# Four rotating homes for the second layer's weights, and a home for each output chunk, in a two-layer decoder kernel

**Profiler page.** How to read it: one execution, slowest core, us unless ns; L and a number is a source line. 1 busy time by engine, 2 the same in 40 slices (tenths; PEclk the granted TensorE clock), 3 DMA queues, 4 the chain that set the end, 5 groups by cost and what they waited for, 6 DMA issues and landing times.

```text
span 625.5 us, 7915 instructions; the slowest of 8 cores (608.6 to 625.5 us)
## 1 busy us (share of the span) xinstructions
PE 580.6 (93%) x3013; PEld 444.0 (71%) x3013; DVE 239.0 (38%) x707; ACT 179.2 (29%) x411; POOL 141.4 (23%) x197
## 2 busy tenths in 40 slices
PE   5999999999999999997999989999898987997896
PEld 3888878577877787885878878886564535775742
DVE  3322666011245555546522123224661342424431
ACT  2021532022226332483610000116122350244521
POOL 1111111002242142133301111111300456214420
PEclk9999999999999999997999999999889995997999
DMA  8765793463243146251224448658954856592343
GB/s 188 221 202 149 207 306 110 152 205 115 83 107 130 34 113 208 92 180 58 76 68 127 143 131 276 184 189 207 306 214 149 292 171 215 134 378 82 92 167 129
DMA packets 31400, 103.08 MB, mean 165 GB/s; under 512 B 5582, under 2 KB 8446, under 8 KB 28802
## 3 DMA queue, kind: packets, MB, share of 16 engines
q0 software_dynamic: 19728, 71.32, 36.7%
q1 hardware_dynamic: 11058, 30.21, 15.9%
q10 hardware_dynamic: 576, 1.05, 0.4%
HBM read 97.43 MB, written 5.12 MB: 164 GB/s over the span
## 4 chain that ended last, share of the span: by engine, by line
PE 78%; DMA 10%; DVE 4%; ACT 3%; another core or an unknown queue 2%; issue 1%; DVEq 1%; SPq 1%; ACTq 0%
PE ps L701 27%; PE ps L1407 9%; PE ps L798 7%; DMA ring<-in_weights 5%; PE ps L967 4%; PE ps L943 4%; DMA states<-in_mlC 3%; PE ps L737 2%; PE ps L729 2%; PE ps L1423 2%; PE ps L1008 2%; PE ps L660 2%; DMA xT<-in_xT 1%; PE ps L1043 1%
## 5 line engine op out<-in xcount | busy, mean ns | idle before, releaser
L701 PE MATMUL ps<-uT,ring 128*128 128x257 f32 x832 | 188.4, 381 | 2.4 <-ACT pt L1620 1.1
L701 PEld LDWEIGHTS ps<-uT,ring 128*128 128x128 f32 x832 | 155.6, 190 | 29.7 <-issue 6.0
L527 POOL DMA_DIRECT2D ring<-in_weights x105 | 57.1, 546 | 386.8 <-PE ps L701 208.1
L798 PE MATMUL ps<-wk,lat 128*128 128x260 f32 (+1 forms) x256 | 65.4, 408 | 3.4 <-ACT QR L1536 3.4
L1407 PE MATMUL ps<-pt,ring 128*128 128x257 f32 x256 | 57.7, 383 | 2.5 <-DMA ring<-in_weights 2.1
L798 PEld LDWEIGHTS ps<-wk,lat 128*128 128x128 f32 x256 | 50.8, 205 | 11.9 <-ACT QR L1536 3.6
L1407 PEld LDWEIGHTS ps<-pt,ring 128*128 128x128 f32 x256 | 47.9, 189 | 10.7 <-DMA ring<-in_weights 2.5
L581 POOL DMA_INDIRECT lat<-in_lat,lat_rows x32 | 31.4, 980 | 62.3 <-PE ps L798 29.5
L1495 ACT ACTIVATE scr<-ps,ones_and_eps 128x514 f32<-128x514 f32 (+5 forms) x16 | 11.7, 733 | 91.0 <-PE ps L709 46.8
L581 POOL DMA_INDIRECT lat<-in_latT,lat_rows x32 | 32.4, 1012 | 8.8 <-issue 8.8
L1606 ACT ACTIVATE pt<-ps 128x257 f32<-128x257 f32 x18 | 6.9, 383 | 89.7 <-PE ps L701 89.7
(11 more groups left out here) (500 smaller groups left out, 751.2 us busy)
## 6 DMA issues: line engine op xcount, KB each, us to landing
ring<-in_weights POOLq DMA_DIRECT2D x104, 512.0 KB
lat<-in_weights SPq DMA_DIRECT2D x8, 1024.0 KB, 6.8
pt<-in_weights POOLq DMA_DIRECT2D x6, 1024.0 KB, 11.6
lat<-in_weights SPq DMA_DIRECT2D x4, 576.0 KB, 4.7
lat<-in_memT SPq DMA_DIRECT2D x2, 1024.0 KB, 7.3
wsm<-in_wsm SPq DMA_DIRECT2D x2, 1024.0 KB
states<-gatescr SPq DMA_DIRECT2D x2, 1024.0 KB, 7.8
pt<-gatescr SPq DMA_DIRECT2D x4, 512.0 KB, 6.4
```

What stands on the lines that cost most here:

```text
L527: pool.dma_start(ring[:, at % 2, a * 1024:a * 1024 + wide], weights[:, a * 1024:a * 1024 + wide]).then_inc(slot_in[at % 2][a].sem, 16)
L701: last = mm(ps[:, bank, 0:T], w[:, k, :], u3[:, k, :], start=k == 0, stop=k == KT - 1)
L798: last = mm(ps[:, 2 * (j % KEY_SETS) + half, 0:260 - first], latT[:, j, c * P:(c + 1) * P], wk[:, 2 * c + half, first:260], start=c == 0, ...
```

**Old kernel.**

| what | value |
|---|---|
| median of 3 runs | 628.68 us (624.88 to 633.71) |
| profiled execution, its own time | 627.3 us |
| profiled execution, span of the slowest core | 625.5 us (cores 608.6 to 625.5) |
| TensorE (PE) busy | 580.6 us, 93% |
| VectorE (DVE) busy | 239.0 us, 38% |
| ScalarE (ACT) busy | 179.2 us, 29% |
| moved by DMA | 103.08 MB, mean 165 GB/s |

**Computes.**

```
for each of 2 layers:
  P = rms_norm(x) @ W_in                # 1024 x 5328, the largest product
  ya = ssd_scan(conv(P.xbc), P.dt)      * silu(z_a)
  yb = mlstm_scan(conv(P.xm), gates)    * silu(z_b), sigmoid(o)
  yc = mla(P.cq, cache pages [16 x 128] + P.ckv, rope)  * silu(z_c)
  yd = cross_attention(P.xq, mem_k, mem_v)              * silu(z_d)
  x = x + concat(ya, yb, yc, yd) @ W_out                # 2048 x 1024
y = rms_norm(x)
```

**Patch.** In layer 1 the input chunks and four of the output chunks go as one stream through four homes (`ring` 0 and 1, `xT`, and a part of the projection's space `pt`); the load into a home waits for the tile that was read from it four chunks before. The other output chunks (0, 5, 6, 7) have homes of their own. Between the half chunks GpSimd issues one gather each, in both layers. SyncE loads layer 1's states and memory cache after the decays of the own tokens are there, ahead of the recurrence. Two of the later tiles (28, 29) come earlier, the turn of the own tiles later, the memory values at page 8 instead of 6 and their turn at page 11 instead of 8, and VectorE turns the sample's rows before it gates the prompt. In layer 0 the first half of the last output tile comes one step later.

```diff
+HOMES = 4
+STREAM_IN = (*range(12), *range(17, 22), *range(12, 17))
+STREAM_OUT = range(R_OUT + 1, R_OUT + 5)
+STREAM = (*STREAM_IN, *STREAM_OUT)
+ML_AT, KR_AT, LAT_AT = 8, 8, 16
...
-TURN_AT, VALUES_AT, VALUES_TURN_AT = 4, 6, 8
+TURN_AT, VALUES_AT, VALUES_TURN_AT = 4, 8, 11
...
+        homes = [ring[:, 0, :], ring[:, 1, :], xT[:, :, :].rearrange("p k t -> p (k t)")[:, 0:SLOT],
+                 out_spare[:, SLOT:2 * SLOT]]
+        out_homes = [out_spare[:, 0:SLOT], homes[2], homes[3], homes[0], homes[1], uT[:, 0:SLOT], big[0], big[1]]
...
+                if l == LAST:
+                    sp.wait_ge(*seg_out(l, 1))
+                    load_states(l)
+                    load_cache()
...
+            def gather_rotary(l, j):
+                if j == 0:
+                    pool.wait_ge(rows_in.sem, 1)
+                    pool.wait_ge(*rot_mm(l, 0))
+                if j < PAGES // 2:
+                    gather(kr[:, j, :], "krope", kr_rows[:, l, j:j + 1], kr_in)
+            def gather_by_feature(l, j):
+                if j == 0:
+                    pool.wait_ge(*n_in(l, 3))
+                if j < PAGES:
+                    gather(latT[:, j, :], "latT", lat_rows[:, l, j:j + 1], latT_in[j // 4])
...
+            def stream_half(i, a):
+                if i < 2:
+                    pool.wait_ge(*(o_mm if a else o_half)(LAST, i - 1))
+                elif i == 2:
+                    pool.wait_ge(*own_ready(0, 1))
+                elif i == 3:
+                    pool.wait_ge(*layer_free(LAST, 0))
+                else:
+                    tile = min(2 * STREAM[i - HOMES] + (a if has_half(i - HOMES, a) else 0), IN_TILES - 1)
+                    pool.wait_ge(*pj_mm(LAST, TILE_ORDER.index(tile) + 1))
+                w, u = slice(a * 1024, (a + 1) * 1024), i % HOMES
+                pool.dma_start(homes[u][:, w], d["weights"][CHUNKS * LAST + STREAM[i]][:, w]).then_inc(
+                    (slot_in[u] if u < 2 else home_in[u - 2])[a].sem, 16)
+            def whole_chunk(m, done):
+                pool.dma_start(out_homes[m], d["weights"][CHUNKS * LAST + R_OUT + m]).then_inc(done.sem, 16)
...
+            def first_layer():
+                for at in range(12):
+                    in_chunk(at)
+                step = 0
+                for at in range(12, AT_OUT + 2):
+                    for a in range(2):
+                        if at >= AT_OUT:
+                            out_half(at - AT_OUT, a)
+                        elif a == 0:
+                            in_chunk(at)
+                        if step < PAGES // 2:
+                            gather_rotary(0, step)
+                        else:
+                            gather_by_feature(0, step - PAGES // 2)
+                        step += 1
+                pool.wait_ge(*fin_saved(0, 48))
...
+            def last_layer():
+                step = 0
+                for i in range(len(STREAM)):
+                    if i == ML_AT:
+                        for n, at, wide in ((RING_IN[AT_QK], 0, 1024), (RING_IN[AT_V], 1024, 512)):
+                            pool.dma_start(out_spare[:, at:at + wide], d["weights"][CHUNKS * LAST + n][:, 0:wide]
+                                           ).then_inc(ml_in.sem, 16)
+                    if i == len(STREAM_IN) + 1:
+                        pool.wait_ge(*tok_mm(LAST, 7))
+                        whole_chunk(0, ml_in)
+                    for a in range(2):
+                        if has_half(i, a):
+                            stream_half(i, a)
+                            if KR_AT <= i < LAT_AT:
+                                gather_rotary(LAST, step)
+                                step += 1
+                            elif i >= LAT_AT:
+                                gather_by_feature(LAST, step - 2 * (LAT_AT - KR_AT))
+                                step += 1
+                pool.wait_ge(*fin_saved(LAST, 48))
+                for j in range(PAGES):
+                    if j == PAGES // 2 + 1:
+                        pool.wait_ge(*mem_mm(LAST, 3))
+                        whole_chunk(5, kr_in)
+                        pool.wait_ge(*k_mm(LAST, PAGES))
+                        whole_chunk(6, latT_in[0])
+                    gather_by_token(LAST, j)
+                pool.wait_ge(*k_mm(LAST, 2 * PAGES))
+                whole_chunk(7, latT_in[1])
...
+            def home(i, a):
+                u, n = i % HOMES, 16 * last_loads(i, a)
+                if u < 2:
+                    pe.wait_ge(*slot_in[u][a](LAST, n))
+                else:
+                    pe.wait_ge(home_in[u - 2][a].sem, n)
+                return homes[u]
+            def weights_of(l, m):
+                return (home(STREAM.index(m // 2), m % 2) if l == LAST else slot(RING_IN.index(m // 2), m % 2)
+                        )[:, m % 2 * 1024:(m % 2 + 1) * 1024]
...
+                if l == LAST:
+                    later(l, 28)
+                    later(l, 29)
...
-                    for m in range(28, 32):
+                    for m in range(30, 32):
...
-                        if m % 4 < 2:
-                            pe.wait_ge(*slot_in[m % 2][a](l, 16 * (loads_of(AT_OUT + m % 4, a, l) + m // 4)))
+                        if 0 < m < 5:
+                            home(len(STREAM_IN) + m - 1, a)
                         elif a == 0:
-                            pe.wait_ge(spare_in[m % 2].sem, 16 * (1 + m // 4))
+                            pe.wait_ge(*{0: ml_in(0, 48), 5: kr_in(l, 16 * PAGES // 2 + 16), 6: latT_in[0](l, 16 * 4 + 16), 7: latT_in[1](l, 16 * 4 + 16)}[m])
                         for g in range(2):
                             at = a * 1024 + g * 512
                             last = mm(ps[g * GROUP:g * GROUP + OWN_N, g, :], own_z[:, MIX_ORDER[i], :],
-                                      out_slots[m % 4][:, at:at + 512], start=i == 0, stop=i == MIX_TILES - 1)
+                                      out_homes[m][:, at:at + 512], start=i == 0, stop=i == MIX_TILES - 1)
...
-                    if m + 2 < OUT_TILES:
+                    if m + 2 < OUT_TILES - 1:
                         out_tile(m + 2, (m + 2) % OUT_BANKS, 0, half)
                     out_tile(m, m % OUT_BANKS, half)
+                    if m == OUT_TILES - 3:
+                        out_tile(OUT_TILES - 1, (OUT_TILES - 1) % OUT_BANKS, 0, half)
...
-                    if j == 5:
-                        gate_prompt(l, 0)
                     if j == TURN_AT + 1:
                         by_token_sample(l)
+                        gate_prompt(l, 0)
...
```

More of the change, by code:

```diff
@@ L114, with loads_of, has_half, last_loads @@
 FILL_OUT_STEPS = {3: 28, 5: 29, 6: 30, 7: 31, 8: 32, 11: 33}
-SPARE_AT = (8, 13)
 NO_SECOND = (AT_QK, AT_V, RING_IN.index(21), RING_IN.index(NO_TILE // 2))
-def loads_of(at, a, l=0):
-    skipped = (AT_QK, AT_V, *SPARE_AT) if l == LAST else ()
-    return len([i for i in range(at % 2, at + 1, 2) if not (a and i in NO_SECOND or i in skipped)])
+def loads_of(at, a):
+    return len([i for i in range(at % 2, at + 1, 2) if not (a and i in NO_SECOND)])
+HOMES = 4
[3 more added lines that the diff above has]
+ML_AT, KR_AT, LAT_AT = 8, 8, 16
+def has_half(i, a):
+    return not a or STREAM[i] not in (NO_TILE // 2, IN_TILES // 2)
+def last_loads(i, a):
+    return len([k for k in range(i % HOMES, i + 1, HOMES) if has_half(k, a)])
 MIX_ORDER = (*range(8), *range(12, 16), *range(8, 12))
@@ L386, in build @@
         g_rows = sig("forget_gate_rows")
-        early_in = sig("early_chunks_in")
+        home_in = [[sig(f"{x}_home_low_in"), sig(f"{x}_home_high_in")] for x in ("x", "z")]
         ml_in = sig("ml_weights_in")
-        s_turn = sig("own_context_turned", 2)
-        spare_in = [sig("out_spare0_in"), sig("out_spare1_in")]
+        s_turn = sig("own_context_and_tiles_turned", 3)
         fin_in, f_sq, f_sum = sig("final_gain_in"), sig("final_norm_squares_and_root"), sig("final_sums_mm")
@@ L486, in _, with load_cache @@
                 load_gate_rows(nmB, 8, 4, nm_in)
+                def load_cache():
+                    sp.dma_start(memk, one("memk", l)).then_inc(mk_in.sem, 16)
+                    sp.dma_start(uT[:, 1024:2048], one("memv", l)).then_inc(mv_in.sem, 16)
                 sp.wait_ge(*r_out(l, 1))
@@ L490, in _ @@
                 sp.dma_start(one("o_m", l), mT[0:4, :]).then_inc(saved.sem, 16)
+                if l == LAST:
+                    sp.wait_ge(*seg_out(l, 1))
+                    load_states(l)
+                    load_cache()
                 sp.wait_ge(*tok_mm(l, 7))
                 load_gate_rows(emm, 12, 4, mt_in)
-                sp.wait_ge(*pj_mm(l, IN_TILES))
-                sp.dma_start(memk, one("memk", l)).then_inc(mk_in.sem, 16)
-                sp.dma_start(uT[:, 1024:2048], one("memv", l)).then_inc(mv_in.sem, 16)
+                if l < LAST:
+                    sp.wait_ge(*pj_mm(l, IN_TILES))
+                    load_cache()
                 sp.wait_ge(*ry_mm(l, 12))
-                load_states(l)
```

(103 more changed lines are left out.)

11 lines of the change are left out of this document (4 added, 7 removed).

**Estimate beforehand.** TensorE was taken to set the end almost everywhere in layer 1 from 310 us on, so only idle time and slow clock could be won: 3.5 + 3 + 3 + 3 = 12.5 us off 628.7, some 616.5 us, range 607 to 628.

**After the run.** New time over old: 0.9689, so faster.

The changed kernel took 609.77 us in the median beside 627.64 us for the kernel before: ratio 0.9689, 95% interval 0.9593 to 0.9785. One of its four executions took 696.97 us with the cores of one die at a lower clock; it is in that median, but the ratios leave such executions out and so are not quotients of the medians. The other three took 607.26 to 610.71 us. The profiled execution took 608.82 us, with a span of 607.0 us on its slowest core, again core 1. PE is busy for 570.1 us instead of 580.6 with the same 3013 matrix instructions, so part of the gain is a faster clock.

A forecast was written before the change was run, and what follows sets the result against it.

The forecast's parts named there:

- The waits for ring weights: Layer 1, L675 and L660: TensorE waited 3.6 and 1.4 us for weights; four homes were to win 3.5 of 5.0 us.
- The DMA engines are full from 437 to 452 us: Layer 1: engines 0.97 busy there, so the rest of the weight waits stays; more homes give earlier starts, not bandwidth.
- The clock gives back 3 us: Layer 1: most of 2.5 us after the weight waits and some of 2.55 us in 568 to 585 us return.
- The states asked for before the recurrence: Layer 1, L798: TensorE waited 3.4 us behind ScalarE, which stood on the 16.51 us states' load; 3 us won.
- The memory values two pages later: Waits at L833, 6.4 us: 3 us won, since with two sets of page keys TensorE soon meets VectorE again.
- The output chunks' own homes end no wait: Output chunks with homes of their own were to end no visible wait; nothing was counted for them.
- The other side: Moved loads meet layer 1's large weights, TensorE waits some 10 us more than saved: about 639 us; slower by over 2%: 0.05.

**Why the prediction was right in its total, and which of its steps missed.**

Forecast were 616.5 us with a range of 607 to 628; measured 609.8, ratio 0.9689 (0.9593 to 0.9785). Direction and range hold; the terms add up to 616.2 rather than 616.5 us. A gain of over 2%, which came, had been given a chance of 0.46, and one within 2% a slightly higher one. The gain, 17.9 us by the medians, is nearly half as large again as the 12.5 us forecast. That the time fell in the range is in part luck: several terms were too small, and against them stood a cost of some 10 us that was not foreseen. Without that cost the kernel takes 599.7 us, below the range.

The main cause of the measured gain is the new stream of layer 1's weights, asked for four chunks ahead instead of two; the second is the new order in the page stages. The best measure of both is a pair of kernels without the early loads. The kernel before with the new page order alone took 624.2 beside 630.7 us, ratio 0.9889 (0.9806 to 0.9972). The changed kernel with its states and cache loaded late again has that page order and the weights' stream, and took 605.4 beside 629.6 us, ratio 0.9625 (0.9566 to 0.9684). So the page order is worth 1.1% and the stream, with its output homes, the gathers' places and the change in layer 0's output product, another 2.6%, some 16 us. Between these two kernels attention fell from 39.1 to 31.7 us, the recurrence from 16.2 to 11.8, layer 1's pages from 39.6 to 35.3 and layer 0's output product by 1.9, while the memory products grew from 38.4 to 41.5 us and the state products from 6.0 to 9.5.

Which part of this is the earlier request was tried for the input chunks: with the four homes kept but these loads held back to two chunks ahead, attention went back from 31.7 to 39.1 us, with waits for weights in it again. The kernel took 626.1 us, ratio 0.9949. Not all of those 16.3 us can be booked to the request: 13.4 us more were spent in the own query stage, where the kernel before was as fast as the changed one. What the output chunks' homes and the gathers' places did for the pages and the recurrence was not tried alone.

Step by step:

- *The waits for ring weights: 3.5 of 5.0 us come back.* Right in kind, too small, and read from a core on which they were small. On core 1, the one of the page, all 5.0 us are gone, but the larger wait (3.6 us) lay in the stretch of the memory products, where a wait of 4.7 us for the large memory weights took its place. On the seven other cores the own tiles alone waited 2.1 to 7.7 us for weights, most of it in the attention stage, and no longer do. That stage fell by 7.5 us in the median over the cores. On core 1 it had 7.2 us of idle time, of which 1.4 us were for weights and 3.4 us for VectorE, and a granted clock of 0.86 in its 40.1 us; it has 1.7 us idle and 0.95 after.
- *The DMA engines are full from 437 to 452 us, so the rest stays; more homes give an earlier start, not bandwidth.* Right, and it also has a price that the sum left out: the chunks fetched ahead meet the large memory weights. PE waited 4.7 us for those on core 1 (1.7 to 4.8 us over the cores), and the two memory stages grew from 38.5 to 42.3 us; with the loads held back they are at 38.0.
- *The clock gives back 3 us: most of 2.5 us after the ring waits and part of 2.55 us behind the states.* The first half missed its place. The memory-value stretch ran at 0.88 after the change as it had at 0.90 before, with one wait replaced by another ahead of it; the clock came back in the attention stage, where PE was busy for 30.7 instead of 32.9 us on core 1. The second half came: layer 1's pages run at 1.00 instead of 0.92. Layer 0's pages too, which the step had not counted.
- *The states asked for before the recurrence: 3 us.* The wait of 3.4 us at the page keys, behind ScalarE, is gone on core 1 (1.3 and 1.5 us of it are left on two others), but the earlier request was not needed for it: with the states asked for late again it is gone too. With these loads put back behind the recurrence in the changed kernel, the pages grew by only 1.5 us and the kernel took 605.4 us, ratio 0.9625. The states took 16.5 us in the kernel before with 3 MB of chunks issued beside them (547.5 to 549.9 us); with the homes it is 1 MB, and they took 9.9 to 14.0 us over the cores. Added to the kernel before with the page order, the early loads took layer 1's pages from 39.6 to 34.2 us while the recurrence grew by 3.0 us. Either of the two, the early loads or the new stream of chunks, frees most of the page stage; doing both pays little more than once.
- *The memory values two pages later: 3 of 6.4 us, since two key sets soon make PE meet VectorE again.* Too small by more than half. With this order alone PE did not meet VectorE again: on core 1 both waits for it are gone. In layer 0's pages waits of 1.4 and 0.8 us for ScalarE came instead, and the idle time fell from 4.3 to 2.3 us. The clock there, which the step had not counted, rose from 0.92 to 1.00 and gave another 2.45 us. Layer 0's pages fell by 4.1 us and layer 1's by 2.8 us, in the median over the cores.
- *The output chunks' own homes end no wait.* They end none, but they start one, and this is the largest thing that the prediction did not see. They and the 1.5 MB of states and cache ahead on SyncE's queue stretched the load of the 512 KB of mLSTM gate rows to 14.1 us on core 1 (17.2 on core 0). VectorE stood on it, PE waited 6.9 us at the mLSTM state product, and the next 10.5 us ran at a granted clock of 0.60. With GpSimd made to wait for the gate rows before it asks for those chunks, the load took 4.9 to 8.0 us over the cores instead of 7.1 to 17.2, the recurrence stage fell from 15.2 to 10.2 us, and the kernel took 599.7 us, ratio 0.9522 (0.9458 to 0.9586). With the early loads taken away instead, the rows took 4.7 to 7.2 us beside the same chunks. The changed kernel had thus given back about a third of what its homes and page order had won.
- *The other side: moved loads meet the second layer's large weights and PE waits some 10 us more.* The collision took place, but with the weights fetched ahead (it is gone when they are held back), and for 3.8 us.

The moved tiles (28, 29, and the turn) were worth nothing in this kernel: 608.8 us without them, ratio 0.9663 (0.9608 to 0.9717). The late gate rows were still there; without them the moves were not tried.

Two points stay open. Layer 0's output product fell by 1.8 to 2.0 us in every kernel with the whole change and in neither of those with the page order or the early loads alone; the later first half of its last tile is the likely reason, but it was not tried alone. And the runs show that both the early loads and the output chunks are needed to make PE wait for the gate rows, but not whether it matters that the early loads are on the same queue as the rows.

The Trainium skill, TensorE: Matmul & The Clock Gate, section What's actually happening, has the clock at one of two levels, 1.2 and 2.4 GHz, by how busy the engine was. By that, a granted clock of 0.60 over 10.5 us is mostly the lower level, and this case agrees in where it fell: behind the 6.9 us of idle time, and back at 1.00 once the wait was taken away. Idle time is not all that goes with it, as the last point below shows.

**What to carry to other kernels.**

Price a wait of TensorE by its idle time and by the slow products behind it together: on core 1, in both page stages and in attention, 0.4 to 0.9 us of slow products went away with each microsecond of idle time (1.3 in layer 0's pages with their order alone). When loads are moved forward, list every small load that something stands on in the stretch that they move into, and order those first: letting 512 KB of gate rows in before the output chunks was worth 10 us here. And when two changes free the same stretch, do one and measure before adding the other.

**What the runs showed that was not expected.**

- A 512 KB load from SyncE took 4.7 to 7.2 us with GpSimd's 1 MB chunk issued 0.3 us behind it and nothing large ahead on its own queue, and 7.1 to 17.2 us with the same chunks behind it and 1.5 MB ahead, the last of which was issued 6 us before it (512.43 and 518.88 us on core 1). A clear queue of its own is no promise: in the kernel before, where those loads come later, the rows took 4.2 to 10.6 us beside the ring's chunks.
- The stretch of own query products is sensitive to when its loads are asked for: held to two chunks ahead it took 27.4 us with PE busy for 17.84 of them, at 303 GB/s and a DMA share of 0.96, where 14.0 us suffice.
- The clock fell in the recurrence without idle time. With the chunks held back until the gate rows were in, core 1 ran at 1.00 from 500.6 to 510.9 us and at 0.86 in the next 11.8 us, of which PE was busy for 11.71; with the states and cache loaded late it was 0.85 in 11.4 us without any idle time. On core 6 of the changed kernel the same products ran at 1.00 and took 10.2 us. What the clock followed there is not shown.
